# An expert mixer with gathers of four experts by 32 tokens in place of two by 64

## The chip, the cores and the metric

One core of one Trainium2 chip runs the whole program. The metric is the device time of one execution in microseconds (us), from the first instruction to the last, as the median of several executions.

## The reference

In short form: one layer of a decoder for 1088 tokens (1024 of a prompt, 64 of samples), width 1024. Two recurrent branches, a merge and an output product give `x`; they stay as they are. The part that matters here is the expert mixer: each token has 8 heads, each head picks 16 of 16384 experts, and each expert is a row of `u_tab` and a row of `v_tab`, 1024 float32 each.

```python
q = (tb @ w_q).reshape(PEER_BLOCK, PEER_HEADS, 2, KEY_HALF)
s = jnp.einsum('thsk,hsnk->thsn', q, sub_keys)
sv, si = lax.top_k(s, 16)
cand = sv[:, :, 0, :, None] + sv[:, :, 1, None, :]
top_s, pos = lax.top_k(cand.reshape(..., 256), 16)
idx = jnp.take_along_axis(cidx, pos, axis=-1)
act = gelu(einsum('thkd,td->thk', u_tab[idx], tb))
out = einsum('thk,thkd->td', softmax(top_s) * act, v_tab[idx])
...
x = x + out
gate = sigmoid(rms_norm(x, g_ple) @ w_ple_gate)
y = rms_norm(x + (p @ w_ple) * gate, g_final)
```

So 1088 x 8 x 16 = 139264 pairs of rows of 8 KB (U and V side by side in one table, `uv`) are fetched: 1141 MB.

## The kernel before

The program is written by hand for five engines, with semaphores; each engine and each queue works in its written order. Up to about 1412 us it does the branches, the merge, the query products and the best keys (lines 484 to 751 on PE). Then comes the gather stage, which the change touches.

**Tiles, slabs, gathers.** Tokens go in 9 tiles of 128 (`NT`; the last has 64). A tile has 2 slabs (`SLABS`) of 64 tokens (`TOK`). One gather is an indirect DMA of 128 rows of 8 KB, issued by POOL (line 478): 2 experts (`J`) for each of 64 tokens, so partition `64*j + token`. A tile has 8 heads x 8 (`Q`) x 2 slabs = 128 gathers, the whole 1088. They land in a ring of 10 slots (`RING`), of 8 KB per partition each. POOL waits for `slot_free` before it fills a slot again (line 477).

**One round** is a head `h`, a `q` and both slabs, so two gathers. DVE multiplies the U half of each slot with the tokens' normed rows `xrep` and sums into `dot` (line 1513). ACT applies gelu (`activations`, line 993). DVE multiplies with the softmax weight (`coef`, line 1454) and spreads the result over a stacked identity `eye` to `dg` (line 1459), a weight matrix of 128 x 64 per gather. DVE does this `diagonals` of a round only after the dots of the next round. PE (`quad`, line 753) multiplies `dg` with the V half: for each half of 512 columns one matmul per slab, slab 0 into PSUM partitions 0 to 63 of `psC`, slab 1 into 64 to 127. The last matmul frees both slots.

**Replicas.** `xrep` has 4 buffers (`REPS`), one per slab, 128 partitions x 4 KB: the same 64 rows are loaded twice, once per expert group, so 2 DMAs of 256 KB on SP's queue (line 393). The first four slabs are loaded before the gathers begin. The others follow once per tile, during tile t for tile t+1, behind the store of tile t-1 and `x2c` (lines 402 to 414).

**Choosing.** `choose(n)` on DVE (line 1390) picks the experts of 2 heads of a tile, 4 batches per tile. `softmax_exp` and `spread` on ACT (lines 970, 979) follow; `spread` copies by 4 small activations into `selq`, then the indices to `idxq`, for which POOL waits. Two batches are chosen before the first dot (lines 1493 to 1496); the others run two batches ahead, one step after each dot (`next(ahead)`).

**Tile's end.** PE starts a tile by adding the residual `x2c` through `ident` (line 794), which needs `psC` empty. ACT's `out(t - 1)` (line 996) copies `psC` to `x3` after the last `quad` of the tile; it stands in ACT's order ahead of the new tile's first `activations`. Then follow, placed by hand between the rounds (head, q) of the next tile: `squares` at (0,0), `mean` on DVE at (0,0) (line 1464), `root` at (0,1), `normed` at (0,2), `turn` on PE at (0,2), `gain` on DVE at (0,3) (line 1475), `ple` on PE at (1,0), the gate product `gate3` in four parts at (1,0) to (1,3) (line 781), `gate` on ACT at (1,3) (line 1018), `gated` at (2,0), then `squares`, `mean`, `root` and `final` up to (2,2), and SP stores `y`. DVE, ACT and PE stop at each of these if what it waits for is late.

Of the kernel before, what the change touches and what calls it, by code (L numbers as in the profile page):

```python
# [8 lines left out]
U32 = mybir.dt.uint32  # L9
# [4 lines left out]
P = 128  # L14
# [14 lines left out]
J = 2  # L29
# [3 lines left out]
REPS = 4  # L33
LOOK = 2
# [26 lines left out]
def first_gather(t, h=0, q=0):  # L61

    return P * t + Q * slabs(t) * h + slabs(t) * q


def round_of(t, h, q):

    return HEADS * Q * t + Q * h + q
# [24 lines left out]
def build(nc, a):  # L93
# [45 lines left out]
    dot = put("dot", [P, 2, Q, SLABS])  # L139
    act = put("act", [P, 2, Q, SLABS])  # L140
    coef = put("coef", [P, 2, Q, SLABS])
# [9 lines left out]
    selq = put("selq", [P, 3, 2, 2, Q, SLABS])  # L151
    idxq = put("idxq", [P, 3, 2, Q, SLABS], U32)
# [81 lines left out]
    dg = put("dg", [P, 2, SLABS, TOK])  # L234
    put = region(R2 + 4096 + 18688 + 64, END)
    x3 = put("x3", [P, D])
# [46 lines left out]
    def _(sp):  # L283
# [103 lines left out]
        def replicas(t, gr):  # L387
            i = SLABS * t + gr
            if i >= REPS:
                u = i - REPS  # L390
                sp.wait_ge(g.dot_ok, first_gather(u // SLABS, HEADS - 1, Q - 1) + u % SLABS + 1)
            for j in range(J):
                sp.dma_start(xrep[TOK * j:TOK * (j + 1), i % REPS, :],
                             a["xn2_scr"][P * t + TOK * gr:P * t + TOK * (gr + 1), :]).then_inc(xrep_in[i % REPS], 16)

# [3 lines left out]
        for gr in range(slabs(0)):  # L399
            replicas(0, gr)  # L400
        sp.dma_start(x2c[:], a["x2_scr"][0:P, :]).then_inc(g.x2c_in, 16)
        for t in range(NT):
            n = rows_of(t)
            if t >= 1:
                sp.wait_ge(g.ple_mm, t)
            sp.dma_start(pT[:, :, 0:n], a["p_T"][:, :, P * t:P * t + n]).then_inc(g.pT_in, 16)
            if t >= 1:
                store(t - 1, P)
            if t + 1 < NT:
                m = rows_of(t + 1)  # L410
                sp.wait_ge(g.x2c_used, t + 1)
                sp.dma_start(x2c[0:m, :], a["x2_scr"][P * (t + 1):P * (t + 1) + m, :]).then_inc(g.x2c_in, 16)
                for gr in range(slabs(t + 1)):
                    replicas(t + 1, gr)
# [7 lines left out]
    def _(pool):  # L422
# [45 lines left out]
        for t in range(NT):  # L468
            for h in range(HEADS):
                batch = 4 * t + h // 2  # L470
                if h % 2 == 0:
                    pool.wait_ge(g.idx_ok, batch + 1)
                for q in range(Q):
                    for gr in range(slabs(t)):
                        n = first_gather(t, h, q) + gr
                        if n >= RING:
                            pool.wait_ge(g.slot_free, n - RING + 1)
                        pool.indirect_dma_start(  # L478
                            out=ring[:, n % RING, :], out_offset=None, in_=a["uv"],
                            in_offset=bass.IndirectOffsetOnAxis(ap=idxq[:, batch % 3, h % 2, q, gr:gr + 1], axis=0),  # L480
                        ).then_inc(gathered[n % RING], 16)
# [3 lines left out]
    def _(pe):  # L485
# [267 lines left out]
        def quad(t, h, q):  # L753
            n0 = first_gather(t, h, q)
            pe.wait_ge(g.diag_ok, round_of(t, h, q) + 1)
            b = q % 2
            last = h == HEADS - 1 and q == Q - 1
            for half in range(2):
                for gr in range(slabs(t)):
                    ins = nc.tensor.matmul(acc[TOK * gr:TOK * (gr + 1), 512 * half:512 * (half + 1)], dg[:, b, gr, :],  # L760
                                           ring[:, (n0 + gr) % RING, D + 512 * half:D + 512 * (half + 1)],
                                           start=False, stop=last, skip_group_check=True)
            ins.then_inc(g.slot_free, slabs(t))
# [24 lines left out]
        for t in range(NT):  # L788
            rows = rows_of(t)
            if t >= 1:  # L790
                pe.wait_ge(g.x3_ok, t)
            pe.wait_ge(g.x2c_in, 16 * t + 16)
            for half in range(2):
                ins = nc.tensor.matmul(acc[0:rows, 512 * half:512 * (half + 1)], ident[0:rows, 0:rows],
                                       x2c[0:rows, 512 * half:512 * (half + 1)], start=True, stop=False,
                                       skip_group_check=True)
            ins.then_inc(g.x2c_used, 1)
            for h in range(HEADS):
                for q in range(Q):
                    quad(t, h, q)  # L800
                    if t >= 1:
                        if (h, q) == (0, 2):
                            turn(t - 1, P)
                        if (h, q) == (1, 0):
                            ple(t - 1, P)
                        if h == 1 and q < 4:
                            gate3(t - 1, P, q)
# [7 lines left out]
    def _(sc):  # L815
# [163 lines left out]
        def spread(n):  # L979
            sc.wait_ge(g.sel_ok, n + 1)  # L980
            if n >= 3:
                sc.wait_ge(g.diag_ok, 2 * Q * (n - 2))
            for gr in range(slabs(n // 4)):
                for j in range(J):
                    ins = nc.scalar.activation(
                        selq[TOK * j:TOK * (j + 1), n % 3, :, :, :, gr],
                        sel[TOK * gr:TOK * (gr + 1)].rearrange("p i s (q j) -> p i s q j", j=J)[:, :, :, :, j], ACT.Copy)
            own(ins)
            nc.scalar.activation(idxq[:, n % 3], selq[:, n % 3, 0], ACT.Copy).then_inc(g.idx_ok, 1)

        def activations(t, h, q):
            sc.wait_ge(g.dot_ok, first_gather(t, h, q) + slabs(t))
            nc.scalar.activation(act[:, h % 2, q, 0:slabs(t)], dot[:, h % 2, q, 0:slabs(t)],  # L993
                                 ACT.Gelu_apprx_tanh).then_inc(g.act_ok, 1)

        def out(t, rows):
            sc.wait_ge(g.slot_free, first_gather(t + 1) if t < NT - 1 else T)
            if t >= 1:
                sc.wait_ge(g.y_ok, t)
            nc.scalar.activation(x3[0:rows, :], acc[0:rows, :], ACT.Copy).then_inc(g.x3_ok, 1)  # L1000

        def squares(t, rows, ready):
            if ready is None:
                sc.wait_ge(g.x3_ok, t + 1)
                sc.wait_ge(g.y_out, t * 16 + 16)
            else:
                sc.wait_ge(ready, t + 1)
            nc.scalar.activation(xn3[0:rows, :], x3[0:rows, :], ACT.Square, accum_out=tail_s[0:rows, 0:1])
            nc.scalar.activation(tail_s[0:rows, 3:4], x3[0:rows, 0:1], ACT.Copy).then_inc(
                g.ss3_ok if ready is None else g.ss4_ok, 1)  # L1010
# [9 lines left out]

        softmax_exp(0)
        spread(0)
        softmax_exp(1)
        spread(1)
        for t in range(NT):
            if t >= 1:
                out(t - 1, P)
            for h in range(HEADS):
                for q in range(Q):
                    activations(t, h, q)  # L1030
                    if t >= 1:
                        if (h, q) == (0, 0):
                            squares(t - 1, P, None)
                        if (h, q) == (0, 1):
                            root(t - 1, P, g.ms3_ok, g.sq3_ok)
                        if (h, q) == (1, 3):
                            gate(t - 1, P)
                        if (h, q) == (2, 0):
                            squares(t - 1, P, g.x4_ok)
                        if (h, q) == (2, 1):  # L1040
                            root(t - 1, P, g.ms4_ok, g.sq4_ok)
                    n = 4 * t + h // 2 + LOOK
                    if n < 4 * NT and h % 2 == 1:
                        if q == 0:
                            softmax_exp(n)
                        if q == 2:
                            spread(n)
        last = NT - 1
        out(last, TS)
# [8 lines left out]
    def _(ve):  # L1058
# [390 lines left out]
        def diagonals(t, h, q):  # L1449
            k = round_of(t, h, q)  # L1450
            m = slabs(t)
            ve.wait_ge(g.act_ok, k + 1)
            ve.wait_ge(g.idx_ok, 4 * t + h // 2 + 1)
            mark(v.tensor_tensor(coef[:, h % 2, q, 0:m], act[:, h % 2, q, 0:m], selq[:, (4 * t + h // 2) % 3, 1, h % 2, q, 0:m], ALU.mult))  # L1454
            if k >= 2:
                tj, hj, qj = (k - 2) // (HEADS * Q), (k - 2) // Q % HEADS, (k - 2) % Q
                ve.wait_ge(g.slot_free, first_gather(tj, hj, qj) + slabs(tj))
# [172 lines left out]
```

## Time and profile before

| what | us |
|---|---|
| median of 3 runs (4331.61 to 4335.22) | 4334.62 |
| profiled execution, its own time | 4337.17 |
| its span, first to last instruction | 4335.4 |
| outside the span | 1.8 |
| first gather issued | 1425.96 |
| DVE busy in the span | 2444.3 (56%) |
| PE busy in the span | 3088.4 (71%) |
| queue of the gathers | 1140.92 MB, 64.4% of 16 engines' span |

The page cuts the span into 40 slices of 108.4 us: the first 13 are the dense part, the other 27 the gather stage. A digit is a busy share in tenths; GB/s is what the 16 DMA engines moved. Queue q0 carries the gathers (and 4-byte semaphore packets), q1 what SP issues. In the table of waits a line says which instruction waited for which; for DVE, ACT and PE this is idle time of the engine.

### The profile page before, as it was taken

How to read it: one execution, taken by the hardware profiler on the slowest of the kernel's cores; microseconds unless marked ns; L12 is line 12 of the kernel's file. 1: busy time of each engine (PE TensorE's matmuls, PEld its weight loads, DVE VectorE, ACT ScalarE, POOL GpSimd, SP SyncE). 2: the span in 40 equal slices, each digit the busy share in tenths (PEclk: the TensorE clock that was granted, in tenths of full speed). 3: DMA queues.
4: the chain of work that ended last, by engine and by line, in shares of the span. 5: the costliest groups of instructions: out<-in, count | busy, mean ns of one | idle time of the engine just before them, and what ended most of it. 6: DMA issues, size and time to landing. Idle time of an engine off the chain costs nothing.

```text
span 4335.4 us, 32402 instructions
## 1 busy us (share of the span) xinstructions
PE 3088.4 (71%) x9588; PEld 1263.4 (29%) x9588; DVE 2444.3 (56%) x6338; ACT 622.1 (14%) x1555; POOL 1432.2 (33%) x1506
## 2 busy tenths in 40 slices
PE   7999999999998455655655555565565565565587
PEld 5555666664565011111111111111111111111121
DVE  7266220001367766666666666666666666666674
ACT  2233310001100101111110110110110111111021
POOL 0364100000000444344444444434444434444431
PEclk9899799999999677877877887777787787787799
DMA  1111011103211899999999999999999999999985
GB/s 71 36 33 34 22 69 39 34 22 119 102 34 30 360 422 421 382 400 421 403 386 422 405 394 421 412 379 421 410 382 421 421 371 421 421 370 421 421 340 247
DMA packets 188209, 1229.25 MB, mean 284 GB/s; under 512 B 26976, under 2 KB 30560, under 8 KB 48032
## 3 DMA queue, kind: packets, MB, share of 16 engines
q0 software_dynamic: 156672, 1140.92, 64.4%
q1 hardware_dynamic: 31408, 86.82, 6.0%
q8 instruction: 55, 0.90, 0.1%
q14 instruction: 74, 0.61, 0.0%
HBM read 1212.68 MB, written 13.80 MB: 283 GB/s over the span
## 4 chain that ended last, share of the span: by engine, by line
PE 42%; DMA 35%; DVE 9%; issue 8%; POOL 3%; ACT 2%; SPq 0%; DVEq 0%; ACTq 0%; POOLq 0%
DMA ring<-in_uv,idxq 35%; PE psC L760 11%; PE psA L499 7%; PE psB L499 6%; PE psA L713 6%; POOL ring L478 3%; PE psB L781 3%; DVE ring L1513 2%; PE psC L701 2%; DVE dg L1459 1%; PE psB L701 1%; PE psC L527 1%; PE psB L731 1%; PE psA L775 1%; PE psC L617 1%
## 5 line engine op out<-in xcount | busy, mean ns | idle before, releaser
L760 PE MATMUL psC<-ring,dg 128*64 128x512 f32 x4352 | 1562.1, 829 | 1144.8 <-DVE dg L1459 1144.1
L478 POOL DMA_INDIRECT ring<-in_uv,idxq x1088 | 1248.9, 1148 | 1917.3 <-PE psC L760 1418.1
L1513 DVE CUSTOM_DVE_ANT_0 ring<-ring,xrep 128x1024 f32<-128x1024 f32 x1088 | 1331.3, 1225 | 752.8 <-DMA ring<-in_uv,idxq 752.3
L760 PEld LDWEIGHTS psC<-ring,dg 128*64 128x64 f32 x4352 | 350.7, 171 | 2339.2 <-DVE dg L1459 1818.7
L993 ACT ACTIVATE act<-dot 128x2 f32<-128x2 f32 (+1 forms) x576 | 116.2, 203 | 2174.9 <-DVE dot L1513 2174.7
L713 PE MATMUL psA<-xn2T,w_q 128*128 128x384 f32 (+1 forms) x768 | 240.0, 473 | 3.9 <-ACT xn2T L960 3.9
L463 POOL MEMSET sv<- 128x288 f32 x1 | 0.3, 338 | 619.9 <-DVE x L1325 619.9
L1459 DVE TENSOR_TENSOR dg<-eye,coef 128x128 f32<-128x128 f32 (+1 forms) x576 | 164.7, 286 | 68.8 <-PE psC L760 7.0
L713 PEld LDWEIGHTS psA<-xn2T,w_q 128*128 128x128 f32 x768 | 145.7, 191 | 92.7 <-issue 7.5
L1312 DVE TENSOR_TENSOR sgb<-psB,sgb 128x384 f32<-128x384 f32 (+1 forms) x24 | 11.4, 528 | 222.7 <-PE psB L499 222.7
L1454 DVE TENSOR_TENSOR coef<-act,selq 128x2 f32<-128x2 f32 (+1 forms) x576 | 86.1, 150 | 87.9 <-ACT act L993 87.7
L781 PE MATMUL psB<-wgate,xn3T 128*128 128x512 f32 (+1 forms) x288 | 131.5, 601 | 0.0
L499 PE MATMUL psA<-xnT,w_xb 128*128 128x384 f32 (+1 forms) x384 | 122.8, 481 | 4.2 <-DMA w_xb<-in_w_xb 3.6
L439 POOL TENSOR_TENSOR cp_t<-A,V 128x64 f32<-128x64 f32 x128 | 58.1, 454 | 202.5 <-DVE s5s L1234 150.2
L499 PE MATMUL psA<-xnT,w_ga 128*128 128x384 f32 (+1 forms) x384 | 118.3, 469 | 0.0
L499 PE MATMUL psB<-xnT,w_gb 128*128 128x384 f32 (+1 forms) x384 | 118.3, 469 | 0.0
L499 PE MATMUL psA<-xnT,w_gp 128*128 128x384 f32 (+1 forms) x384 | 118.3, 469 | 0.0
L499 PE MATMUL psB<-ybT,w_yb 128*128 128x384 f32 (+1 forms) x384 | 118.3, 469 | 0.0
L1306 DVE TENSOR_TENSOR mg<-psB,sga 128x384 f32<-128x384 f32 (+1 forms) x24 | 11.4, 528 | 148.9 <-PE psB L499 148.9
L1350 DVE MAX8 svh<-psB 128x8 f32<-128x128 f32 x144 | 29.9, 280 | 107.0 <-PE psB L731 107.0
L1513 DVE DVE_READ_ACCUMULATOR2_ANT dot<- 128x1 f32 x1088 | 90.0, 83 | 0.0
L499 PEld LDWEIGHTS psA<-xnT,w_xb 128*128 128x128 f32 x384 | 74.7, 196 | 51.4 <-issue 5.3
(286 smaller groups left out, 2920.9 us busy)
## 6 DMA issues: line engine op xcount, KB each, us to landing
ring<-in_uv,idxq POOLq DMA_INDIRECT x1088, 12.6
xrep<-xn_scr SPq DMA_DIRECT2D x34, 256.0 KB, 16.8
w_q<-in_w_q SPq DMA_DIRECT2D x16, 512.0 KB, 3.3
w_xb<-in_w_xb SPq DMA_DIRECT2D x8, 512.0 KB, 3.3
w_gb<-in_w_gb SPq DMA_DIRECT2D x8, 512.0 KB, 3.4
w_ga<-in_w_ga SPq DMA_DIRECT2D x8, 512.0 KB, 3.3
w_gp<-in_w_gp SPq DMA_DIRECT2D x8, 512.0 KB, 3.4
w_yb<-in_w_yb SPq DMA_DIRECT2D x8, 512.0 KB, 3.4
```

Source lines behind the costliest of these rows:

```text
L439: own(nc.gpsimd.tensor_tensor(cp_t[:], A8[:], prev.unsqueeze(1).broadcast_to([P, 2, 2, PAIRS]), ALU.mult))
L478: pool.indirect_dma_start(out=ring[:, n % RING, :], out_offset=None, in_=a["uv"], in_offset=bass.IndirectOffsetOnAxis(ap=idxq[:, batch % 3 ...
L499: ins = nc.tensor.matmul(ps[:, c, 0:width], w[:, k, cols], moving[:, k, o:o + width], start=(k == 0), stop=(k == n - 1))
L527: ins = nc.tensor.matmul(psC[:, j % 2, :], xnT[:, k, j:TP:STEP], wxa[:, k, :], start=(k == 0), stop=(k == KD - 1))
L701: ins = nc.tensor.matmul(ps[0:n, half, :], mgT[:, k, P * t:P * t + n], wout[:, k, 512 * half:512 * (half + 1)], start=(k == 0), stop=(k == ...
L713: ins = nc.tensor.matmul(psA[:, c, 0:n], w_q[:, s, k, :], xn2T[:, k, o:o + n], start=(k == 0), stop=(k == KD - 1))
L760: ins = nc.tensor.matmul(acc[TOK * gr:TOK * (gr + 1), 512 * half:512 * (half + 1)], dg[:, b, gr, :], ring[:, (n0 + gr) % RING, D + 512 * h ...
L781: ins = nc.tensor.matmul(psB[0:rows, half, :], xn3T[:, k, 0:rows], wgate[:, k, 512 * half:512 * (half + 1)], start=(k == 0), stop=(k == KD ...
L993: nc.scalar.activation(act[:, h % 2, q, 0:slabs(t)], dot[:, h % 2, q, 0:slabs(t)], ACT.Gelu_apprx_tanh).then_inc(g.act_ok, 1)
L1454: mark(v.tensor_tensor(coef[:, h % 2, q, 0:m], act[:, h % 2, q, 0:m], selq[:, (4 * t + h // 2) % 3, 1, h % 2, q, 0:m], ALU.mult))
L1459: v.tensor_tensor(dg[:, q % 2, 0:m, :], eye[:].unsqueeze(1).broadcast_to([P, m, TOK]), coef[:, h % 2, q, 0:m].unsqueeze(2).broadcast_to([P ...
L1513: ins = v.tensor_tensor_reduce(ring[:, n % RING, 0:D], ring[:, n % RING, 0:D], xrep[:, i % REPS, :], 1.0, 0.0, ALU.mult, ALU.add, dot[:, h ...
```

## The change

Four experts by 32 tokens per gather (`J` = 4, `TOK` = 32, `Q` = 4, `SLABS` = 4), 34 slabs of 32 gathers, worked off one slab after the other. A round `r` is two gathers of one slab. The number of gathers and their bytes stay. `dg` is 128 x 32 per gather; PE multiplies it with four quarters of V, 256 columns each, quarter `c` into PSUM partitions `32c` to `32c+31`; `psC` has a bank for each of two slabs, and each gather frees its own slot. `xrep` has 2 buffers, each filled by 4 DMAs of 32 rows (128 KB). All 4 batches of a tile are chosen one tile ahead, and the first 4 before the first dot. `spread` has 16 small activations. The steps of the tile's end move to other rounds, and `out` works per slab, behind the third round of the next one.

```diff
-J = 2
+J = 4
 TOK = P // J
 Q = TOPK // J
 SLABS = P // TOK
-REPS = 4
-LOOK = 2
+GATHERS = HEADS * Q
+QW = D // SLABS
+REPS = 2
+EXP_AT = (7, 19, 31, 43)
+SPREAD_AT = (13, 25, 37, 49)
...
+        def replicas(slab):
+            if slab >= REPS:
+                sp.wait_ge(g.dot_ok, GATHERS * (slab - REPS + 1))
             for j in range(J):
+                sp.dma_start(xrep[TOK * j:TOK * (j + 1), slab % REPS, :],
+                             a["xn2_scr"][TOK * slab:TOK * (slab + 1), :]).then_inc(xrep_in[slab % REPS], 16)
...
+        replicas(0)
         sp.dma_start(x2c[:], a["x2_scr"][0:P, :]).then_inc(g.x2c_in, 16)
+        sp.dma_start(pT[:], a["p_T"][:, :, 0:P]).then_inc(g.pT_in, 16)
         for t in range(NT):
+            for slab in range(slabs_to(t), slabs_to(t + 1)):
+                if slab + 1 < slabs_to(NT):
+                    replicas(slab + 1)
+                if slab % SLABS == 2 and t >= 1:
+                    store(t - 1, P)
...
             if t + 1 < NT:
                 m = rows_of(t + 1)
+                sp.wait_ge(g.x2c_used, slabs_to(t + 1))
                 sp.dma_start(x2c[0:m, :], a["x2_scr"][P * (t + 1):P * (t + 1) + m, :]).then_inc(g.x2c_in, 16)
...
+        def begin(slab):
+            t, rows = slab // SLABS, rows_of(slab // SLABS)
+            if slab >= 2:
+                pe.wait_ge(g.x3_ok, slab - 1)
+            pe.wait_ge(g.x2c_in, 16 * t + 16)
+            lo = TOK * (slab % SLABS)
+            for c in range(SLABS):
+                ins = nc.tensor.matmul(psC[TOK * c:TOK * (c + 1), slab % 2, 0:QW], ident[0:rows, lo:lo + TOK],
+                                       x2c[0:rows, QW * c:QW * (c + 1)], start=True, stop=False, skip_group_check=True)
+            ins.then_inc(g.x2c_used, 1)
+
+        def weigh(slab, r):
+            pe.wait_ge(g.diag_ok, GATHERS // 2 * slab + r + 1)
+            for i in range(2):
+                n = GATHERS * slab + 2 * r + i
+                for c in range(SLABS):
+                    ins = nc.tensor.matmul(psC[TOK * c:TOK * (c + 1), slab % 2, 0:QW], dg[:, r % 2, i, :],
+                                           ring[:, n % RING, D + QW * c:D + QW * (c + 1)], start=False,
+                                           stop=(2 * r + i == GATHERS - 1), skip_group_check=True)
+                ins.then_inc(g.slot_free, 1)
...
+            for r in range(GATHERS // 2):
+                weigh(slab, r)
+                if t >= 1 and slab % SLABS == 0:
+                    if r == 6:
+                        turn(t - 1, P)
+                    if r == 8:
+                        ple(t - 1, P)
+                    if 9 <= r < 13:
+                        gate3(t - 1, P, r - 9)
...
-        softmax_exp(0)
-        spread(0)
-        softmax_exp(1)
-        spread(1)
-        for t in range(NT):
-            if t >= 1:
-                out(t - 1, P)
...
+        for n in range(4):
+            softmax_exp(n)
+            spread(n)
+        for slab in range(slabs_to(NT)):
+            t = slab // SLABS
+            for r in range(GATHERS // 2):
+                activations(slab, r)
+                if slab >= 1 and r == 2:
+                    out(slab - 1)
+                if t >= 1 and slab % SLABS == 0:
+                    if r == 2:
+                        squares(t - 1, P, None)
+                    if r == 4:
+                        root(t - 1, P, g.ms3_ok, g.sq3_ok)
+                    if r == 14:
+                        gate(t - 1, P)
...
-        for _ in choose(0):
-            pass
-        for _ in choose(1):
-            pass
+        for n in range(4):
+            for _ in choose(n):
+                pass
...
+                if before is not None:
+                    diagonals(*before)
+                before = (slab, r)
+                if t >= 1 and slab % SLABS == 0:
+                    if r == 3:
+                        mean(t - 1, P, g.ss3_ok, g.ms3_ok)
+                    if r == 5:
+                        normed(t - 1, P)
+                    if r == 7:
+                        gain(t - 1, P)
+                if t >= 1 and slab % SLABS == 1:
+                    if r == 0:
+                        gated(t - 1, P)
+                    if r == 2:
+                        mean(t - 1, P, g.ss4_ok, g.ms4_ok)
+                    if r == 4:
+                        final(t - 1, P)
```

`out(slab)` is four activations of 32 partitions x 256 columns from `psC` to `x3`, which has two buffers now; on PE each slab begins with `begin(slab)`.

## Rows read from the trace of the kernel before

**Rows 1.** The page, part 2: the span in 40 slices of 108.4 us.
```profile
DMA  1111011103211899999999999999999999999985
GB/s 71 36 33 34 22 69 39 34 22 119 102 34 30 360 422 421 382 400 421 403 386 422 405 394 421 412 379 421 410 382 421 421 371 421 421 370 421 421 340 247
```

**Rows 2.** The DMA view of 1500 to 1600 us: queue of the gathers, and their issues.
```profile
q0 software_dynamic: 5785, 42.12, 101.3%
...
ring<-in_uv,idxq POOLq DMA_INDIRECT x40, 12.5
```

**Rows 3.** Windows: us, busy (instructions) of five engines; PEclk, DMA share, GB/s.
```profile
1429.00:1760.00 331.00, 180.34 (x508) 39.84 (x510) 224.70 (x535) 33.96 (x121) 154.55 (x134) 0.75 1.01 421
1760.00:1862.00 102.00, 71.24 (x204) 20.28 (x202) 68.79 (x166) 20.93 (x48) 42.09 (x38) 0.82 0.93 373
...
2436.00:2537.00 101.00, 67.36 (x210) 19.82 (x212) 69.82 (x170) 20.94 (x48) 40.60 (x38) 0.88 0.97 390
...
3783.00:3887.00 104.00, 70.05 (x206) 20.66 (x208) 69.82 (x171) 20.93 (x48) 45.62 (x39) 0.85 0.95 378
4120.00:4200.00 80.00, 63.86 (x136) 19.97 (x134) 51.39 (x149) 19.39 (x47) 22.57 (x21) 0.91 0.81 310
```

**Rows 4.** The waits of 1440 to 4290 us: total, times, longest.
```profile
ACT xn L1018 <- PE psB L781: 135.9, 8, 19.7
DVE coef L1454 <- ACT act L993: 87.7, 8, 15.8
...
ACT x L1000 <- PE psC L760: 67.4, 8, 9.9
DVE tail_s L1464 <- ACT tail_s L1009: 42.8, 8, 5.8
DVE xn3T L1475 <- PE psA L490: 28.1, 8, 4.8
```

**Rows 5.** The DMA view of 1863 to 1870 us, its two main queues.
```profile
q0 software_dynamic: 270, 1.96, 66.9%
q1 hardware_dynamic: 271, 0.98, 34.7%
```

**Rows 6.** The same view of 1870 to 1884 us.
```profile
q0 software_dynamic: 447, 3.27, 77.1%
q1 hardware_dynamic: 298, 0.95, 24.9%
```

**Rows 7.** The same view of 2209 to 2222 us.
```profile
q0 software_dynamic: 411, 2.97, 75.4%
q1 hardware_dynamic: 293, 0.94, 26.0%
```

**Rows 8.** The DMA view of 1500 to 4300 us.
```profile
q1 hardware_dynamic: 6352, 15.40, 1.6%
...
xrep<-xn_scr SPq DMA_DIRECT2D x26, 256.0 KB, 18.2
```

**Rows 9.** Timeline, start of the gather stage: start, us, engine, line, operation.
```profile
1412.54 0.43 DVE L1397 TENSOR_TENSOR cand<-sv 128x256 f32<-128x256 f32 x1 [0.21 <-DVE exs L1374]
...
1423.80 0.95 ACT L985 ACTIVATE selq<-sel 64x32 f32<-64x32 f32 x4 [5.38 <-DVE sel L1446]
...
1425.96 1.15 POOL L478 DMA_INDIRECT ring<-in_uv,idxq  x1 [317.56 <-ACT idxq L989]
...
1434.71 0.19 DVE L1446 TENSOR_TENSOR sel<-expt,esum 128x32 f32<-128x32 f32 x1
...
1435.25 1.29 DVE L1513 CUSTOM_DVE_ANT_0 ring<-ring,xrep 128x1024 f32<-128x1024 f32 x1
...
1441.53 0.29 DVE L1459 TENSOR_TENSOR dg<-eye,coef 128x128 f32<-128x128 f32 x1
...
1445.84 0.94 POOL L478 DMA_INDIRECT ring<-in_uv,idxq  x1 [6.90 <-PE psC L760]
```

**Rows 10.** Timeline, matmuls of two pairs of gathers in mid-tile.
```profile
2410.09 1.94 PE L760 MATMUL psC<-ring,dg 128*64 128x512 f32 x8 [1.70 <-DVE dg L1459]
2414.71 3.58 PE L760 MATMUL psC<-ring,dg 128*64 128x512 f32 x8 [2.68 <-DVE dg L1459]
```

**Rows 11.** Timeline, the gate product after the last gather.
```profile
4310.15 13.90 PE L781 MATMUL psB<-wgate,xn3T 128*64 128x512 f32 x32
```

More of the change, by code:

```diff
@@ L138, in build @@
     iota = put("iota", [P, TOPK])
[L139 to L141 removed]
+    dot = put("dot", [P, 4, 2])
+    act = put("act", [P, 4, 2])
+    coef = put("coef", [P, 4, 2])
     negm = put("negm", [P, 2])
@@ L751, in _ @@
         scores(HEADS - 1, 1)
[L753 to L763, printed above, removed]
+        def begin(slab):
[17 more added lines that the diff above has]
+                ins.then_inc(g.slot_free, 1)
         def turn(t, rows):
@@ L787, in _ @@
         pe.wait_ge(g.wp_in, 16)
[L788 to L807, printed above, removed]
+        for slab in range(slabs_to(NT)):
+            t = slab // SLABS
+            begin(slab)
+            for r in range(GATHERS // 2):
[7 more added lines that the diff above has]
+                        gate3(t - 1, P, r - 9)
         turn(NT - 1, TS)
@@ L996, in out, with activations @@
[L996 to L1000, printed above, removed]
+            nc.scalar.activation(idxq[:, t % 2, :, 2 * b:2 * b + 2], selq[:, t % 2, 0, :, 2 * b:2 * b + 2],
+                                 ACT.Copy).then_inc(g.idx_ok, 1)
+        def activations(slab, r):
+            sc.wait_ge(g.dot_ok, GATHERS * slab + 2 * r + 2)
+            nc.scalar.activation(act[:, r % 4], dot[:, r % 4], ACT.Gelu_apprx_tanh).then_inc(g.act_ok, 1)
@@ L1002, in squares, with out @@
+        def out(slab):
+            t = slab // SLABS
+            lo = TOK * (slab % SLABS)
+            sc.wait_ge(g.slot_free, GATHERS * (slab + 1))
+            if t >= 2:
+                sc.wait_ge(g.y_ok, t - 1)
+            for c in range(SLABS):
+                ins = nc.scalar.activation(x3[lo:lo + TOK, t % 2, QW * c:QW * (c + 1)],
+                                           psC[TOK * c:TOK * (c + 1), slab % 2, 0:QW], ACT.Copy)
+            ins.then_inc(g.x3_ok, 1)
         def squares(t, rows, ready):
@@ L1019, in gate @@
                                  ACT.Sigmoid).then_inc(g.gate3_ok, 1)
-        softmax_exp(0)
-        spread(0)
-        softmax_exp(1)
-        spread(1)
-        for t in range(NT):
-            if t >= 1:
-                out(t - 1, P)
[L1028 to L1047, printed above, removed]
+        for n in range(4):
+            softmax_exp(n)
+            spread(n)
+        for slab in range(slabs_to(NT)):
+            t = slab // SLABS
+            for r in range(GATHERS // 2):
[10 more added lines that the diff above has]
+                if t >= 1 and slab % SLABS == 1:
+                    if r == 1:
+                        squares(t - 1, P, g.x4_ok)
+                    if r == 3:
+                        root(t - 1, P, g.ms4_ok, g.sq4_ok)
+                i = GATHERS // 2 * (slab % SLABS) + r
+                if t + 1 < NT:
+                    if i in EXP_AT:
+                        softmax_exp(4 * (t + 1) + EXP_AT.index(i))
+                    if i in SPREAD_AT:
+                        spread(4 * (t + 1) + SPREAD_AT.index(i))
         last = NT - 1
-        out(last, TS)
+        out(slabs_to(NT) - 1)
         squares(last, TS, None)
```

151 lines of the change are left out of this document (58 added, 93 removed).

## The prediction, made before the change was run

> **What bounds the kernel now.** I read the slices first: from the 14th on the DMA engines are full and move 421 to 422 GB/s, with a dip at each tile's end [rows 1]. Then the DMA view of a quiet stretch: the gathers alone take 101% of the engines and move 42.12 MB in 100 us [rows 2]. One gather (1.049 MB) so costs 2.49 us and all 1088 cost 2709 us. A gather also takes 12.5 us from issue to landing [rows 2], five times its cost: about five are queued, and a hold-up of the engines behind them reaches the DMA only when it eats that stock. So DMA bounds the stage, and a change can gain only in the dips, or by moving fewer bytes.
>
> The windows size the dips. Quiet: 421 GB/s. The stretch from each of the first seven tiles' ends up to the replica loads is 100 to 104 us long at 373 to 390, mean 381; the first, the best and the seventh stand in [rows 3]. That is 101.6 x 40/421 = 9.7 us lost in each, 68 in seven. The eighth, in the last tile, loses 80 x 111/421 = 21 us [rows 3]. Together 89 us without work for the DMA engines.
>
> The waits tell why [rows 4]. At a tile's start ACT waits for the last `quad` (67.4 us in 8 times, `out`), DVE then for `mean` (42.8). Later ACT waits at `gate` for the gate product (135.9), so `activations` behind it are late, and DVE waits for `coef` (87.7). DVE also waits for `turn` (28.1). DVE's three sum to 158.6 us, 20 per tile, of which 9 were absorbed and 11 reached the DMA.
>
> The other dip is not idleness but dear bytes. From 1863 us on, `y` and `x2c` (128 partitions) go beside the gathers: 1.96 + 0.98 MB in 7 us, 420 GB/s, no loss [rows 5]. Then the replicas, 64 partitions per DMA: in 14 us only 3.27 MB of gathers and 0.95 of replicas [rows 6]; the gathers alone would have moved 5.89. So 0.95 MB displaced 2.62, 2.76 per byte. At the next tile 0.94 MB displaced 5.47 - 2.97 = 2.50, 2.66 per byte [rows 7]. I take 2.7. The engines read as full all the while.
>
> **The change, part by part.**
>
> *Gathers:* same number and bytes, 2709 us. POOL issues as many.
>
> *Replicas:* before, 26 DMAs of 256 KB fall between the gathers [rows 8], 6.8 MB. Now 34 slabs x 4 DMAs of 128 KB, of which those of the first two slabs go ahead: 128 DMAs, 16.8 MB. The extra 10.0 MB cost 10.0 x 2.7/421 = **+64 us** if a transfer to 32 partitions is as dear per byte as one to 64. No row shows 32. From below, they cost their bytes, as in [rows 5]: the new total would be 40 us against today's 44, so -4. From above, twice today's price per byte, as halving the partitions from 128 to 64 raised it 2.7 times: 215 us, +171. I take the middle, the price of the nearest row. The Trainium skill ("SBUF — State Buffer", section "Door 1: The DMA port swizzle") says that partitions 0 to 63 reach the same 8 of 16 ports as 0 to 31; that speaks for the middle, and the trace agrees for 64 against 128.
>
> On SP's queue they wait for the dots of the slab before last, then have a slab (80 us) to land; the store and `pT` in front of them wait for steps long done by then. Cost nothing; without that cover DVE's first dot of a slab would wait.
>
> *Tile's end:* `out(slab - 1)` stands behind the third round, when the last `weigh` is done, and `psC` has a second bank: ACT waits for nothing. `squares` is two rounds (10 us) into the tile and `mean` one round later, so DVE's 5.4 us per tile go. `gate` moves from one round after the last part of `gate3` begins to two, and `gated` two rounds further: the 11 us go, or nearly. `turn` and `gain` stay neighbours: 3.5 us per tile remain, below the 9 absorbed today. So of 89 us I keep 1 per tile, 8: **-81**. Bounds: all 89 gone, or, if only the first episode goes and the `coef` one stays, half: -44.
>
> *PE.* Today a pair of gathers takes 1.94 us at full clock, 3.58 at half [rows 10]; a single column group streams 512 columns in 13.90/32 = 0.434 us per record [rows 11], so eight records would be 3.5 us one after the other: two groups run side by side. The new pair has 16 records of half the columns. With two side by side it costs the same 1.94 to 3.58, with four about half; DMA gives it 4.97. Both fit, so nothing on the path. In rounds 8 to 12 `ple` and `gate3` add 40 records: 17.4 + 5 x 1.94 = 27 us in 25; the 2 us are inside what was absorbed. Freeing slots singly gives POOL one a microsecond or two earlier. That lengthens the stock in flight and moves no byte.
>
> *DVE and ACT.* DVE has the same dots and choose steps and smaller `dg`s. `spread` has 16 activations of 0.24 [rows 9] instead of 4, 3.8 us, inside the 5 us of a round. Nothing on the path.
>
> *Start.* Two `choose` took 22.4 us, 1412.54 to 1434.90 [rows 9]. Four end at 1457.3 and four `eye` copies at 1457.9: the first dot comes 22.6 later. `spread(0)` is 2.8 longer, so POOL's first gather goes at 1428.7, not 1425.96. Ten slots are full of data 24.9 us after it, at 1453.6 (plus a transfer delay that both sides share). Refill: today 10.6 us after the first dot (1435.25 to 1445.84, with a pair of 3.68); with the first slot free half a pair earlier, 8.8: 1466.7. **+13 us** of empty DMA and **+3** of a later beginning. Bounds 10 and 20.
>
> *End.* `out` in four pieces and a slower clock on PE, which has rested more: +1.
>
> Sum: +64 - 81 + 16 + 1 = 0. Profiled 4337.17; the median of the runs is 2.6 lower, so 4335 for the median. **I forecast no change, 4336,** with a range of its own of 4310 to 4362 (replica price 2 to 3.4 instead of 2.7: 17 us either way; end of tiles and start: 20; the two together some 26).
>
> **Rivals.**
>
> *Cheap replicas, faster.* If the high price is due to long queues of DMAs on one half of the partitions and not to the half itself, short bursts of four small ones cost less. At 1.0 per byte: -4 instead of +64, 4268; at 1.6, 4292. For: the gathers pass `y` and `x2c` freely [rows 5]. Against: both bursts show the same price [rows 6, 7].
>
> *A price per DMA, slower.* Take the price of a 256 KB replica apart: 262 KB x 2.7/421 = 1.68 us. If only the doubled bytes of a half transfer (1.25 us) go with size and 0.43 us is per DMA, 128 DMAs cost 128 x (0.62 + 0.43) = 134 us against 44: +90 instead of +64, 4362. It decides wherever the price is over 2 per byte. The skill ("DMA: Bandwidth & Descriptors", section "Bandwidth") rates transfers of 64 KB far below those of 1 MB; by its direction this is the case, and no row here shows sizes apart.
>
> *Quarter price, slower.* 32 partitions are twice as dear: +107 on the sum, 4443. Against: only that nothing shows it.
>
> *PE becomes the bound, slower.* If column groups of 32 do not run side by side, a pair is 3.5 us at full and 6.9 at half clock against 4.97. The granted clock averages 0.75 in the quiet stretch [rows 3]; PE would catch up at full clock but lose the gate rounds, about 8 us per tile: 4400. Against: two groups do run so [rows 10, 11].
>
> *A stall that stays, slower.* Each move rests on rounds of 5 us; if DVE still waits for `gate` as today, 37 us stay: 4373.
>
> **How the numbers follow.** A measurement can tell 0.2%, 8.7 us, from no change. Forecast 0.45 (inside its range: faster 0.12, same 0.19, slower 0.14), cheap replicas 0.20, price per DMA 0.15, quarter price 0.07, PE 0.05, stall 0.08. Faster 0.32, same 0.19, slower 0.49, so the sign is open and the likeliest single case is the sum. The range 4280 to 4400 leaves out the quarter price and the cheapest replicas.
>
> **What would show it.** Right: quiet windows still at 421 GB/s; no `mean` or `coef` wait of DVE in the list; every slab's burst of replicas at 300 GB/s for about 3.3 us; between the first ten gathers and the next a gap of 13 us. Wrong: bursts at 350 or more (cheap) or longer than 4.5 us (dear); PE with records one after the other and waits of POOL for it; `gate` waiting over 10 us. The forecast is wrong if the replica price misses 2 to 3.4 per byte, or if the stages between are not full of DMA.

## The result, and the profile after

The changed kernel takes **4364.74 us** (median of 4 runs, 4359.44 to 4367.87) against 4334.51 for the kernel before on the same chip (4331.61 to 4335.22): ratio 1.007, 95% interval 1.0052 to 1.0087. It is slower by some 30 us. The profiled execution took 4367.87 us, its span is 4365.3.

The page of after, part 2, answers to [rows 1]:

```profile
DMA  1111021112201799999999999999999999999995
GB/s 71 35 32 34 22 74 34 36 33 109 101 29 30 323 404 414 402 405 413 403 410 406 413 399 403 412 394 413 407 398 413 405 396 413 413 392 413 409 407 229
```

The DMA engines are full again, but nearly all slices stand at 392 to 416 GB/s where before most stood at 421, and the dip at each tile's end is shallower. Windows of after (us, busy (instructions) of PE, PEld, DVE, ACT, POOL; PEclk, DMA share, GB/s), against [rows 3]:

```profile
1820.00:1840.00 20.00, 8.25 (x64) 3.36 (x56) 14.11 (x30) 3.96 (x10) 7.34 (x6) 0.50 0.93 378
1840.00:1860.00 20.00, 20.00 (x88) 7.94 (x88) 15.20 (x42) 5.46 (x23) 10.00 (x9) 0.89 1.00 401
...
1960.00:2020.00 60.00, 21.28 (x176) 6.54 (x176) 40.39 (x101) 11.05 (x40) 24.69 (x22) 0.50 1.01 421
2160.00:2180.00 20.00, 9.22 (x66) 3.95 (x59) 14.61 (x34) 4.08 (x11) 8.48 (x7) 0.50 0.90 361
```

From 1970 to 2020 the gathers are alone and move 21.04 MB, so 421 GB/s as before, with TensorE's granted clock at 0.50. One dip of 20 us at 361 to 378 is left at each tile's end. The waits of 1440 to 4320 us, against [rows 4]:

```profile
POOL ring L476 <- PE psC L767: 1443.7, 537, 24.3
DVE ring L1519 <- DMA ring<-in_uv,idxq: 951.1, 985, 3.7
...
DVE xn3T L1484 <- PE psA L488: 30.4, 8, 3.9
...
ACT xn L1023 <- PE psB L788: 19.5, 8, 3.9
```

DVE's waits for `mean` and `coef` (42.8 and 87.7 us in [rows 4]) are gone from the list, and the one for `turn` stays. The replicas, in the DMA view of 1528 to 1545 us (queues: packets, MB, share) and of 1520 to 4320, against [rows 6 to 8]:

```profile
q0 software_dynamic: 787, 5.71, 90.9%
q1 hardware_dynamic: 192, 0.52, 10.9%
```
```profile
xrep<-xn_scr SPq DMA_DIRECT2D x128, 128.0 KB, 8.1
```

The gathers alone would have moved 17 x 0.421 = 7.16 MB; 0.52 MB of replicas displaced 1.45, or 2.8 per byte. The start, against [rows 9]:

```profile
1428.71 1.15 POOL L476 DMA_INDIRECT ring<-in_uv,idxq  x1 [318.73 <-ACT idxq L989]
...
1440.64 0.94 POOL L476 DMA_INDIRECT ring<-in_uv,idxq  x1 [0.30 <-issue]
1465.90 0.94 POOL L476 DMA_INDIRECT ring<-in_uv,idxq  x1 [24.32 <-PE psC L767]
```

**A balance of the stage.** From the packet records I take the first and the last row that a gather moved. Between them lie 139264 rows (1088 x 128), and a quiet stretch moves 51.46 rows of 8 KB per us (421.6 GB/s), so 2706 us of the stage are the gathers themselves. The rest is *lost time*: 157.2 us before (1428.7 to 4292.1) and 183.7 after (1431.4 to 4321.3), +26.5. The first row comes 2.7 later and what follows the last is 0.7 longer: +30 in all. I use this number for every run below.

Of the 183.7, the first 60 us hold 13.8 (0.6 before). A burst of replicas costs 155 to 187 rows, 3.0 to 3.6 us; 32 of them make 107 (before some 44). `y`, `x2c` and `pT` are 9.1 MB in both, some 24 us at 1.1 per byte (an estimate, with the price measured further down). What remains is 39 us after, against 89 before: there the forecast had 8.

### The profile page after: what moved, and what is told of

It is laid out like the page before. It is cut to its first block, busy times and chain, and to the rows that moved or that the text cites. A ratio compares the mean times of both kernels' runs of the same rounds, so it can differ in the third digit from the quotient of the medians.

```text
span 4365.3 us, 42099 instructions
## 1 busy us (share of the span) xinstructions
PE 2562.1 (59%) x14176; PEld 1241.2 (28%) x14176; DVE 2412.8 (55%) x6276; ACT 733.0 (17%) x2047; POOL 1445.2 (33%) x1506
## 4 chain that ended last, share of the span: by engine, by line
DMA 45%; PE 35%; DVE 8%; issue 6%; POOL 4%; ACT 1%; SPq 0%; DVEq 0%; ACTq 0%; POOLq 0%
DMA ring<-in_uv,idxq 45%; PE psA L497 7%; PE psB L497 6%; PE psA L711 5%; PE psC L767 4%; POOL ring L476 4%; PE psB L788 2%; PE psC L699 2%; PE psB L699 1%; PE psA L782 1%; PE psC L525 1%; PE psB L729 1%; DVE dn L1274 1%; PE psC L615 1%; DVE dg L1468 1%
## 5 line engine op out<-in xcount | busy, mean ns | idle before, releaser
L767 PE MATMUL psC<-ring,dg 128*32 128x256 f32 x8704 | 1009.8, 612 | 1712.4 <-DVE dg L1468 1712.4
L767 PEld LDWEIGHTS psC<-ring,dg 128*32 128x32 f32 x8704 | 315.4, 154 | 2410.7 <-DVE dg L1468 2148.0
L994 ACT ACTIVATE act<-dot 128x2 f32<-128x2 f32 x544 | 110.6, 203 | 2367.5 <-DVE dot L1519 2367.4
L1468 DVE TENSOR_TENSOR dg<-eye,coef 128x64 f32<-128x64 f32 x544 | 122.9, 226 | 58.3 <-DVE coef L1464 1.8
L985 ACT ACTIVATE selq<-sel 32x16 f32<-32x16 f32 x544 | 123.2, 226 | 27.6 <-DVE sel L1451 21.7
```

Source lines behind the costliest of these rows:

```text
L767: ins = nc.tensor.matmul(psC[TOK * c:TOK * (c + 1), slab % 2, 0:QW], dg[:, r % 2, i, :], ring[:, n % RING, D + QW * c:D + QW * (c + 1)], s ...
L985: ins = nc.scalar.activation(selq[TOK * j:TOK * (j + 1), t % 2, :, gr, 2 * b:2 * b + 2, :], sel[TOK * gr:TOK * (gr + 1)].rearrange("p i s ...
L994: nc.scalar.activation(act[:, r % 4], dot[:, r % 4], ACT.Gelu_apprx_tanh).then_inc(g.act_ok, 1)
L1468: v.tensor_tensor(dg[:, r % 2], eye[:].unsqueeze(1).broadcast_to([P, 2, TOK]), coef[:, r % 4].unsqueeze(2).broadcast_to([P, 2, TOK]), ALU. ...
```

## The experiments

All are timed against the kernel before on the same chip, in three batches, in which its median was 4333.6, 4335.9 and 4337.0 us. Times of different batches therefore compare to within some 3 us. The first batch asked for the two terms of the sum, replica price and tile's end.

**Replicas to 128 partitions.** POOL's queue copies each 32-token block four times into a DRAM tensor `rep`, in the query stage. In the stage:

```diff
-            for j in range(J):
-                sp.dma_start(xrep[TOK * j:TOK * (j + 1), slab % REPS, :],
-                             a["xn2_scr"][TOK * slab:TOK * (slab + 1), :]).then_inc(xrep_in[slab % REPS], 16)
+            sp.dma_start(xrep[:, slab % REPS, :], a["rep"][P * slab:P * (slab + 1), :]).then_inc(xrep_in[slab % REPS], 16)
```

> The changed kernel with one edit: the replicas are written four times over to a DRAM buffer ahead of the gather stage (POOL's queue, idle then), and each slab's xrep comes by one DMA of 128 rows to 128 partitions instead of four DMAs of 32 rows to 32. Theory (a transfer to part of the partitions displaces 2.7 bytes of gathers per byte, one to all 128 about 1): 16.8 MB at 1.0 instead of 2.7 per byte, 68 us less, 4297 us. Rival (the price comes from the number of small DMAs or from the length of the queue): the number of DMAs falls from 128 to 32, so about the same gain, and this run alone doesn't tell the two apart; the next one does. Rival (the rows of 4 KB themselves are dear, wherever they go): no change, 4365.

Measured: 4303.96 (4300.76 to 4305.72), ratio 0.9924 (0.9908 to 0.9941): 61 below after, and below before. Its burst, the DMA view of 1520 to 1537 us:

```profile
q0 software_dynamic: 910, 6.59, 93.2%
q1 hardware_dynamic: 144, 0.52, 7.7%
```

The same 0.52 MB now displace 7.16 - 6.59 = 0.57 MB, 1.1 per byte. But this run also has fewer and larger transfers, and no row is read twice within a slab. Two other transfers of the same run separate these. The last `x2c` is one DMA of 64 different rows to 64 partitions; here it is in the DMA view of 4022 to 4032 us, and below it 1940 to 1960, with a replica, a `y` and a `pT` (128 KB to 128 partitions):

```profile
q0 software_dynamic: 484, 3.51, 92.0%
q1 hardware_dynamic: 80, 0.26, 8.9%
```
```profile
q0 software_dynamic: 987, 7.18, 86.2%
q1 hardware_dynamic: 560, 1.18, 15.2%
```

The first displaces 4.21 - 3.51 = 0.70 MB with 0.26, 2.7 per byte, though no row is repeated. The second displaces 8.42 - 7.18 = 1.24 MB with 1.18, 1.05 per byte, though one of its transfers is as small as a replica of after. So the price hangs on the partitions that one transfer reaches, not on its bytes, its size or its source.

**Replicas in two DMAs of 64 partitions.**

```diff
-            for j in range(J):
-                sp.dma_start(xrep[TOK * j:TOK * (j + 1), slab % REPS, :],
-                             a["xn2_scr"][TOK * slab:TOK * (slab + 1), :]).then_inc(xrep_in[slab % REPS], 16)
+            lo = min(TOK * slab, T - 2 * TOK)
+            for j in range(2):
+                sp.dma_start(xrep[2 * TOK * j:2 * TOK * (j + 1), slab % REPS, :],
+                             a["xn2_scr"][lo:lo + 2 * TOK, :]).then_inc(xrep_in[slab % REPS], 16)
```

> The changed kernel with each slab's xrep loaded by two DMAs of 64 rows to 64 partitions instead of four of 32 to 32; half the partitions so hold the rows of other tokens, which changes values and no work. Bytes are the same. Theory (price per byte by the partitions reached, the same for 32 and 64): no change, 4365 within 6 us, bursts of 128 rows as long as before. Rival (a price per DMA of 0.43 us): 64 DMAs fewer, 28 us less, 4337. Rival (32 partitions dearer than 64): a gain too, more than 28.

Measured: 4361.3 (4355.01 to 4364.41), ratio 1.0058 (1.004 to 1.0076); lost time 179.1. Its burst at 1524 to 1544 us leaves 6.96 of 8.42 MB to the gathers for 0.52 of replicas, 2.8 per byte. Half as many DMAs are worth at most the 4 us or so by which it lies below after, and the ranges overlap. A price per DMA, my slower rival, would have shown in half of its 128 x 0.43 us, 27. So 32 partitions are as dear as 64 by the byte, as far as 4 us in 107 can tell.

**The gain one round later** (`turn` stays at round 6; `gain` and all behind it move by one round). The rounds now stand in a table, here the entry for `gain`:

```diff
+ATS = {'SQ1': 2, 'ME1': 3, 'RO1': 4, 'NO': 5, 'TU': 6, 'GA': 8, 'PL': {9: (0, 1)}, 'W': 4, 'G3': 10, 'GT': 15, 'GD': 17, 'SQ2': 18, 'ME2': 19, 'RO2': 20, 'FI': 21}
...
-                    if r == 7:
+                    if i == AT["GA"]:
                         gain(t - 1, P)
```

> The changed kernel with gain on DVE one round later (8 instead of 7), so two rounds behind turn on PE, and all later steps of the tile's end one round later too; no work changed. Theory (the 3.8 us for which DVE waits for turn open the hold-up that leaves the DMA engines dry for some 2 us at round 8, and PE's ple and gate product in the next rounds add the other half): DVE's waits for turn vanish, the first dip goes, 8 x 2 = 15 us less, 4350. Rival (only PE's work in rounds 8 to 12 counts): within 4 us of 4365.

**The gate product spread out** (one matmul per round over 16 rounds instead of four in four, two per round in the last tile, `ple` in two halves); in the same table:

```diff
+ATS = {'SQ1': 2, 'ME1': 3, 'RO1': 4, 'NO': 5, 'TU': 6, 'GA': 7, 'PL': {8: (0,), 9: (1,)}, 'W': 1, 'G3': 10, 'GT': 27, 'GD': 29, 'SQ2': 30, 'ME2': 31, 'RO2': 32, 'FI': 33}
```

> The changed kernel with the PE work of the tile's end spread out: ple in two halves in rounds 8 and 9, the gate product one matmul per round in rounds 10 to 25 (two per round in the last tile) instead of four per round in 9 to 12, and gate, gated and final behind it; gain stays at round 7. Theory (PE is at half clock when ple and the first gate part come, 5.8 us for 8 records and then more than 4.97 us per round, so slots come late): the dip at rounds 8 to 10 loses its second half, 8 x 2 = 15 us less, 4350. Rival (only DVE's wait for turn counts): within 4 us of 4365. Rival (PE stays at half clock all through and its longer total costs something): 4370.

Measured: 4363.75 (4361.25 to 4368.42), ratio 1.0066 (1.005 to 1.0083), and 4364.12 (4361.5 to 4368.25), ratio 1.0065 (1.0049 to 1.0082). Both theories missed. The spread left the dip as it was. The later gain is the odd one: DVE's 30 us of waiting for `turn` are gone from the waits and the dip is gone from the windows, and the time is the same. Its windows show the loss elsewhere, with full engines. From 1970 to 2020 the gathers are alone and move 20.73 MB in this run, 415 GB/s, against 21.04 MB in after; from 3240 to 3270 they are alone too:

```profile
1820.00:1840.00 20.00, 11.13 (x75) 4.85 (x76) 16.12 (x36) 4.27 (x12) 10.08 (x8) 0.59 1.01 422
1960.00:2020.00 60.00, 22.40 (x188) 6.73 (x180) 41.74 (x104) 10.86 (x40) 25.49 (x24) 0.50 1.01 416
...
3240.00:3270.00 30.00, 11.61 (x96) 3.57 (x96) 23.13 (x56) 7.34 (x16) 14.50 (x13) 0.50 1.01 402
```

The second batch asked whether the tile's end costs anything, and took up the start and the kernel before.

**A thin product on PE.** In the first eight tiles:

```diff
-                    ins = nc.tensor.matmul(psA[0:rows, half, :], pT[:, k, 0:rows],
-                                           wple[:, k, 512 * half:512 * (half + 1)], start=(k == 0), stop=(k == 1))
+                    w = 512 if t == NT - 1 else 16
+                    ins = nc.tensor.matmul(psA[0:rows, half, 0:w], pT[:, k, 0:rows],
+                                           wple[:, k, 512 * half:512 * half + w], start=(k == 0), stop=(k == 1))
```

and the same for `gate3`.

> The kernel after, with the p-branch and the gate product of the first eight tiles cut to 16 of each 512 columns (that part of the computation is left out: 40 matmuls per tile stay, each far shorter; the last tile is whole). Theory (what is lost at the tile's end is PE's: ple and gate3 at half clock hold weigh up by some 17 us of PE time per tile): the 4 us per tile that the DMA engines lose there come back, 32 in all: 4333, between 4328 and 4340. Rival (the dip is the chain of ACT and DVE steps, turn and gain above all, and PE's 40 matmuls are hidden): 4360 to 4365. Second rival (the two earlier edits, gain one round later and the gate product spread out, gained nothing because the DMA engines lose this time anyway, whatever is done at the tile's end): 4362 to 4367.

**The thin product, and thin gate, gated and final.**

> As the run with the thin p-branch and gate product, and gate, gated and final of the first eight tiles also cut to 16 of 1024 columns (those parts are left out). Theory (PE's matmuls are the cost): the same as that run within 4 us. Rival (ACT's and DVE's full-width steps cost as well, 4.7 us of DVE per tile): 5 to 15 us below it. If neither run falls below 4360, the time lost in the stage is not the tile's end at all.

Measured: 4363.04 (4360.02 to 4364.94), ratio 1.0054 (1.0037 to 1.0072), and 4365.05 (4356.14 to 4369.67), ratio 1.0061 (1.0043 to 1.0079). Neither falls below 4360, so the theory of the thin product (4333) missed. That run leaves most of PE's work of the tile's end out and keeps its dip:

```profile
1820.00:1840.00 20.00, 8.24 (x64) 3.36 (x56) 14.17 (x30) 3.96 (x10) 7.38 (x6) 0.50 0.92 372
1840.00:1860.00 20.00, 16.90 (x112) 11.34 (x110) 15.14 (x42) 5.35 (x23) 11.52 (x11) 0.50 1.01 410
```

**Two of four chooses moved into the first slab.**

```diff
-        for n in range(4):
+        for n in range(2):
             for _ in choose(n):
                 pass
...
+                if slab == 0:
+                    ahead = (step for part in (choose(2), choose(3), choices(1)) for step in part)
...
                     next(ahead, None)
+                    if slab == 0 and r < 8:
+                        next(ahead, None)
+                        next(ahead, None)
```

> The kernel after, but only two of the first tile's four choose batches go ahead of the first dot, as before; the other two go into the first slab, three steps behind each of its first sixteen dots, and ACT's exponentials and spreads of them stand between its first activations. Theory (four chooses ahead of the first dot leave the DMA engines empty for about 13 us): the first dot comes 22 us earlier, about 10 of the 13 us come back, 3 stay because the first spread is longer: 4355, between 4351 and 4359. Rival (the stage has slack elsewhere that takes the 13 us up, so the start cost nothing): 4364. Second rival (DVE, now with three steps behind each dot, runs out of time later in the first slab): the gap only moves to about 50 us later, and the time stays at 4362 to 4366.

Measured: 4353.49 (4348.49 to 4357.76, 10 runs), ratio 1.0035 (1.0023 to 1.0047), 11 below after, as expected; lost time 172.6. POOL waits 5.88 us for its 11th slot instead of 24.32:

```profile
1441.58 0.93 POOL L476 DMA_INDIRECT ring<-in_uv,idxq  x1 [0.36 <-ACT idxq L989]
1449.64 0.94 POOL L476 DMA_INDIRECT ring<-in_uv,idxq  x1 [5.88 <-PE psC L767]
```

**The kernel before with full-width replicas** (one DMA per slab from `rep`, as above).

> The kernel before, with its replicas too taken from a copy in DRAM by one DMA of 128 partitions per slab instead of two of 64; POOL's queue makes the copy in the query stage. Theory (half-partition transfers displace 2.7 bytes per byte, full ones about 1.05 as in the kernel after): the 44 us of replicas shrink to 17, and the copy costs as little as it did there: 4309, between 4304 and 4315. Then the rest of the change (4304 against this) is worth some -5 us, since the tile's ends give less than the start takes. Rival (before, the replicas came in long queues at the tile's end, at their dearest, and fall to their bytes): 4300, and the rest of the change is worth nothing or costs.

Measured: 4321.15 (4308.96 to 4322.35, 7 runs), ratio 0.9955 (0.9939 to 0.9971). In the profiled execution the lost time is 130.2, down by the 27 expected, and that run took 4311.71; the median fell by 15 only, so it misses the expected 4304 to 4315. Its seven runs spread over 13 us, so the difference of 17 to the changed kernel with the same replicas, in whose favour it is, is uncertain: the ranges allow 3 to 22, and the lost times (130.2 against 119.4) say 11.

**What the DMA engines do.** The thin tails, the later gain and the spread product all gave 182 to 184 us of lost time. So I counted, from the packet records, how many gather rows had been moved when DVE began each dot, and took off the 128 of every gather up to its own. The least of this in a stretch I call the *lead*: data that *some* DMA engines have moved of later gathers, while DVE still waits for the last rows of an earlier one. In microseconds of traffic (rows / 51.46), the least in each 100 us from the time given:

```
            1500 1600 1700 1800 1900 2000 2100 2200 2300 2400 2500
before       1.7  2.7  0.3  0.5  1.6  1.9  0.3  0.9  1.8  0.4  0.6
after        1.5  1.8  3.4  2.0  2.8  4.1  2.2  2.4  3.7  5.2  2.3
gain later   1.6  1.6  3.1  3.7  5.3  6.1  6.1  6.3  6.4  6.2  6.4
```

The lead grows by about 1 us per 100, falls back at each dip (1800, 2100 and 2500 in after), and without dips settles at 5.8 to 6.6. So the parts of a gather do not keep step. How many parts are late is seen from its semaphore, which it raises by one sixteen times. For the gathers from 2000 us on, in those slots of the ring whose increments are all in the trace (half of the slots or more), the median time from the first to the last but one and to the last:

| run | 15th, us | 16th, us |
|---|---|---|
| before | 1.7 | 2.3 |
| after | 2.5 | 5.9 |
| gain later | 2.2 | 8.0 |

In the last of these every such gather has its sixteenth part more than 3 us behind the fifteenth. One part in sixteen is late, and the others are not. I take the parts for those of the 16 DMA engines. A gather is whole only when its slowest part has landed, so in a dip the engines ahead run dry when they have used up the stock, and they would have to wait for the slowest anyway. The last batch tested this.

**A hold-up on purpose.** DVE adds a dead tile to itself, 4 times (then 8 times) 1.2 us in a row, in the third slab of seven tiles, far from the tile's end:

```diff
+                if t >= 1 and slab % SLABS == 2 and r == 8:
+                    for _ in range(4):
+                        ve.wait_ge(g.v_g, count[0])
+                        mark(v.tensor_tensor(xn3T[:], xn3T[:], xn3T[:], ALU.add))
```

> The kernel after, with four more additions of 128x1024 on DVE (1.2 us each, into a tile whose values are no longer needed, so nothing of the result changes) in the ninth round of every tile's third slab, seven times, where the gathers otherwise run undisturbed. The packet records of the run with the gain later led to this theory: the 16 DMA engines do not keep step; the data that lies beyond the last complete gather grows to 4 or 5 us of traffic within a tile, falls back to 2 at each dip, and stays at 6 where the dip was taken away. The slowest engine has most of the 15 us of stock before it and never runs dry in a dip; only the engines ahead of it do, and they would have had to wait for it anyway. So a further hold-up of 5 us costs nothing: 4365, between 4361 and 4370, with a new dip in the third slab and a smaller one at the tile's end. Rival (the DMA engines lose what DVE is late, as I read the tile's end at first): 4 to 5 us in each of seven tiles, 4393 to 4400.

> The same with eight additions, 9.8 us in a row, in each of seven tiles. Theory (the slowest engine's stock of about 15 us, less what a round needs, is not eaten up): at most 2 us per tile, 4365 to 4380. Rival (every microsecond beyond the stock that shows as a dip today is lost): 9 us per tile, 4425 to 4435.

Measured: 4361.89 (4358.66 to 4364.88), ratio 1.0061 (1.0041 to 1.0082), and 4363.03 (4355.13 to 4366.05), ratio 1.0066 (1.0046 to 1.0086). 69 us of extra DVE work in the way of the dots cost nothing. The shorter one says less than it seems: it left no dip of its own (422 GB/s in 2000 to 2020, 351 in 2160 to 2180), against what was expected, so its 5 us were taken up by the stock in flight. The longer one did make a dip. Its windows, and its additions:

```profile
2000.00:2020.00 20.00, 7.74 (x64) 2.38 (x64) 19.51 (x40) 4.16 (x11) 7.39 (x7) 0.50 0.85 326
2160.00:2180.00 20.00, 12.78 (x66) 5.58 (x66) 16.82 (x38) 1.32 (x5) 8.48 (x7) 0.59 1.01 416
```
```profile
L1535 DVE TENSOR_TENSOR xn3T<-xn3T x56: 1218/1226/1272, 1993.1 to 4034.0; 128x1024 f32<-128x1024 f32 x56
```

The dip has moved: 326 GB/s in 2000 to 2020, where the windows at the top show 421, and 416 at the tile's end, where they show 361. In this run the lead lies at 0.7 to 3.3 throughout, and a gather's sixteenth part comes 3.1 us after the first.

**The two gains together.** The full-width replicas and the two moved chooses; then the same with the later gain and the spread gate product.

> The kernel after with the two edits that gained: replicas by one DMA of 128 partitions per slab from a copy in DRAM, and two of the four chooses moved into the first slab. If the two gains add (61 and 11 us, which lie in different places): 4293, between 4288 and 4298, 0.9% below the kernel before. If the copy on POOL's queue and the earlier first dot get into each other's way in the first 40 us of the stage: 4300 to 4304.

> The same with the gain one round later and the gate product spread over sixteen rounds as well, the two edits that gained nothing by themselves. Theory (the slowest DMA engine bounds the stage, whatever the others lose in the dips): the same as the run with the two gains within 4 us. Rival (the two edits were each hidden by the other, and pay when made together): the 4 us per tile come back, 30 us below it: 4263.

Measured: 4289.35 (4286.27 to 4293.31), ratio 0.9896 (0.9877 to 0.9916), and 4286.34 (4283.58 to 4289.63), ratio 0.9887 (0.9867 to 0.9907). The gains add, and the tail's schedule again gives nothing that can be told from zero (3 us). Both beat both kernels. The second one's page:

```profile
GB/s 72 35 33 33 25 70 34 35 26 112 234 73 20 288 421 421 421 419 416 414 420 413 415 417 418 417 416 416 418 413 417 417 416 416 416 416 416 414 418 223
```

## Why the prediction came out as it did

The range held the time (4280 to 4400), but it owes that to its width: the likeliest case, no change, was 29 us off, just above its own range of 4310 to 4362. The sign was left open, with 0.49 for slower.

- **Replicas, +64: right.** 2.8 per byte where I took 2.7; 107 us against 44 in the stage; and 61 us come back with full-width transfers. The nearest row was the right choice. The Trainium skill ("SBUF — State Buffer", section "Door 1: The DMA port swizzle") says both reach the same half of the ports; the run with 64 partitions (4361.3) agrees. The rival *cheap replicas* falls. The rival *price per DMA* gave 4362, closest to the time, for a wrong reason: half as many DMAs gave 4 us or less of the 27 that it asks for. The Trainium skill ("DMA: Bandwidth & Descriptors", section "Bandwidth") rates a transfer of 64 KB far below one of 1 MB; here, where the queues are full, 256 KB in place of 128 KB changed the time by no more than 4 us. *Quarter price* falls with it.
- **Start, +13 and +3: right.** First issue 1428.71, forecast 1428.7; the 11th at 1465.90, forecast 1466.7; 13.8 us lost in the first 60, and 11 us come back with the two chooses moved.
- **End, +1: right** (0.7).
- **PE on the path: nothing, right.** The 16 records of a pair take 1.93 us even at half clock, where two groups took 3.58 [rows 10], so all four column groups run side by side: one after the other they would take the 6.9 us of the rival. I had bounded this but not chosen it. Thinning PE's work of the tile's end changed nothing, and *PE becomes the bound* falls. *A stall that stays* falls too: ACT's wait for the gate product is 19.5 us in 8 times, and DVE's for `coef` is off the list.
- **Tile's end, -81: this step failed.** The waits went as forecast: `mean` and `coef` are gone, DVE's three waits sum to 30.4 us instead of 158.6. But the lost time outside replicas, start and the transfers both kernels have fell from 89 to 39, not to 8: -50. The sum is then +64 - 50 + 16 + 1 = +31, against +30 measured. That it fits is no further proof, as the 39 is what the balance leaves over.

The wrong part of the step was its measure. I read every GB/s missing in a dip as stage time, and a dip without its wait as time won. The runs show that the dip of some 4 us per tile in after is free: taken away (later gain) or moved (longer hold-up), it leaves the time as it is. Whether the 89 us of before were in part of this kind wasn't tried. "Below the 9 absorbed today" did not hold for the DMA engines, since DVE's 3.8 us for `turn` do make a dip that goes with them; it held for the time. And the "1 us per tile" left out what is lost to the uneven pace, about 4 per tile, with or without a dip. In the run with the later gain, where the lead stands still, quiet stretches move 415 instead of 421 GB/s; over 2706 us that alone is an estimated 39 us.

Open: the packet records don't name their engine. That one part in sixteen lags is shown; that it is always the same engine is argued from the lag, which holds at 8 us from gather to gather. Why it lags, and why the lag stops growing at some 6 us of traffic, wasn't tried. It isn't the replicas' width: in the run with full-width ones the lead grows within a tile as well (to 5.6). The Trainium skill ("DMA: Bandwidth & Descriptors", section "iDMA fabric — 4 AXI ports for 8 engines, asymmetric across TPBs") notes of another traffic, inside an explanation that it calls unconfirmed, that a bulk load runs at the pace of its slowest engine; the longer hold-up and the later gain agree with that much.

## What to carry to other kernels

Before costing a dip in DMA traffic as lost time, ask whether the last share of a transfer, not the mean of the engines, sets the pace: a deliberate hold-up in a quiet place, long enough to make a dip of its own, tells it in one run. Load what must be replicated with transfers that span all 128 partitions, even at the price of a copy in DRAM: here that was worth 1.4%. And work put ahead of the first consumer of a ring costs transfer time as soon as the ring is full: here 22 us of DVE cost 13 of DMA, and the same steps behind the first dots gave 11 back.

## What the hardware showed that I had not expected

- One part in sixteen of each gather falls behind the others: the lead of the rest grows by about 1 us of traffic per 100 us and settles at some 6 us when nothing holds it up. Then the whole stream moves 415 GB/s instead of 421.
- A transfer to 32 or 64 partitions displaces 2.7 to 2.8 bytes of full-width traffic per byte; one to 128 displaces 1.1, in the same place and with the same bytes.
- Four column groups of 32 run side by side: 16 records in 1.93 us at a granted clock of 0.50. PE is busy 23.2 us of 60 in a quiet stretch (1540 to 1600) where it was busy 180 of 331, and the granted clock is 0.50 there where it was 0.75 [rows 3]; the traffic is 421 in both.
